# First tile's output weights moved into two projection sections that are loaded again, with its mixing at closer steps and 22 projection units between the gather slots

### What does this kernel compute?

```python
n = rmsnorm(h, norm_mix_g[l])
proj = n @ w_in[l]                       # 1024 -> 6 sections of 512 columns, and 8 gate columns
u, vm, o_pre, i_pre, f_pre, qs, ks_, vs = jnp.split(proj, splits, axis=-1)
ym = mlstm_mixer(u, vm, o_pre, i_pre, f_pre, ...)
ys = stick_breaking_mixer(qs, ks_, vs, sb_norm_g[l], valid)
h = h + jnp.concatenate([ym, ys], axis=-1) @ w_out[l]
n = rmsnorm(h, norm_ffn_g[l])
# peer_ffn: 8 heads, 128 picks for each token; each pick is one row of expert_u and one of expert_v
q = (xt @ w_query).reshape(T, Hh, 2, PEER_HALF)
s = jnp.einsum('thpc,pnc->thpn', q, sub_keys)      # then the top 16 of 128 x 128
act = jax.nn.gelu(jnp.einsum('td,thkd->thk', xt, expert_u[eidx]), approximate=False)
out = jnp.einsum('thk,thkd->td', g * act, expert_v[eidx])
```

### What was edited?

Six units for qs of tiles 3 to 8 go from the front to the slots, and two more v units (tiles 3 and 4) and 2qs come behind the u and ks units of the front, which now holds 30 units; 22 are between slots. w_out for tile 1 is put in the space of qs and so once their units of tile 1 are done; after tile 1's mixing both sections are loaded from w_in again. The steps of tile 1's mixing and of the gates stand closer, folds are placed anew, and qs of later tiles goes through the shared stage buffers.

```diff
 UNITS_A = ([(0, "u"), (1, "u"), ..., (1, "qs"), (1, "so")]
-           + [(T, n) for T in range(2, TILES) for n in ("u", "ks")] + [(T, "qs") for T in range(2, TILES)])
-UNITS_B = [... '2v 2so 2vs 3v 3so 3vs 4v 4so 4vs 5v 6v 7v 8v 5so 5vs 6so 6vs 7so 7vs 8so 8vs'.split()]
-FRONT_B = 3
+           + [(T, n) for T in range(2, TILES) for n in ("u", "ks")])
+UNITS_B = [... '2v 3v 4v 2qs 2so 2vs 3qs 3so 3vs 5v 6v 7v 8v 4qs 4so 4vs 5qs 6qs 7qs 8qs 5so 5vs 6so 6vs 7so 7vs 8so 8vs'.split()]
+FRONT_B = 6
-Q_SECTIONS = ("u", "ks", "qs", "v")
-ACC_FOLDS = 24
+Q_SECTIONS = ("u", "ks", "v", "qs")
+W_OUT_IN = (("qs", "so"), ("so", "vs"))
+ACC_FOLDS = 16
...
-    _at, _by = {0: (0.6, 3), 1: (3.6, 3)}.get(_T, (12.6 + 6 * (_T - 2), 3))
+    _at, _by = {0: (0.6, 3), 1: (3.6, 3)}.get(_T, (12.6 + 4.4 * (_T - 2), 2.4))
...
-for _m, _at in ((0, 22), (3, 22.5), ..., (84, 53.5), (92, 55), (93, 56), (97, 57)):
+for _m, _at in ((0, 21.8), (3, 22.2), ..., (84, 45.6), (92, 47), (93, 48), (97, 49)):
     put(_at + 0.3, ("mix", _m))
-put(57.8, ("rows1", 1))
-put(58.3, ("fold", (0, 4)))
-put(59.5, ("scores", 0))
+put(49.8, ("rows1", 1))
+put(50.2, ("fold", (0, 4)))
+put(51.2, ("scores", 0))
...
-UNIT_SLOTS = dict(zip((4, 9, 13, 17, 21, 25) + tuple(range(26, 86, 5)), UNITS_B[FRONT_B:]))
-FOLD_SLOTS = {at: n for n, at in enumerate([-6, -5, -4, -3, 2, 3, 4, 5, 8, 9, 10, 11]
-                                           + [53,54,58,59,64,65,69,70], 12)}
+UNIT_SLOTS = dict(zip((3, 6, 9, 12, 15, 18, 21, 23, 25, 27, 35, 37, 45, 47, 49, 51, 53, 55, 63, 68, 73, 78), UNITS_B[FRONT_B:]))
+FOLD_SLOTS = {at: n for n, at in enumerate([-6, -5, -4, -3, 31, 32, 33, 34, 41, 42, 43, 44]
+                                           + [59, 60, 61, 62, 67, 72, 77, 82], 12)}
...
             def load_w_out(i, again):
-                n = (("u", "ks"), ("so", "vs"))[again][i]
-                sp.wait_ge(unit_done, ORDINAL[(LAST, n)])
+                n = W_OUT_IN[again][i]
+                sp.wait_ge(unit_done, ORDINAL[(LAST if again else 1, n)])
...
             def load_w_q(i):
                 sp.wait_ge(unit_done, ORDINAL[(LAST, n)])
-                if n in ("u", "ks"):
-                    sp.wait_ge(mixed, 1)
...
-                    if what == (LAST, "ks"):
+                    if what == (1, "so"):
                         load_w_out(0, 0)
                         load_w_out(1, 0)
-                    if what == (LAST, "qs"):
-                        load_w_q(2)
+                    if what == (LAST, "ks"):
+                        load_w_q(0)
+                        load_w_q(1)
...
                 if kind == "mix" and what == 84:
-                    load_w_q(0)
-                    load_w_q(1)
+                    sp.wait_ge(mixed, 1)
+                    for n in W_OUT_IN[0]:
+                        load_section(n)
```

More of the change, by code:

```diff
@@ L122 @@
 UNITS_A = ([(0, "u"), (1, "u"), (0, "ks"), (1, "ks"), (0, "v"), (1, "v"), (0, "vs"), (1, "vs"), (1, "qs"), (1, "so")]
-           + [(T, n) for T in range(2, TILES) for n in ("u", "ks")] + [(T, "qs") for T in range(2, TILES)])
-UNITS_B = [(int(x[0]), x[1:]) for x in '2v 2so 2vs 3v 3so 3vs 4v 4so 4vs 5v 6v 7v 8v 5so 5vs 6so 6vs 7so 7vs 8so 8vs'.split()]
-FRONT_B = 3
+           + [(T, n) for T in range(2, TILES) for n in ("u", "ks")])
+UNITS_B = [(int(x[0]), x[1:]) for x in '2v 3v 4v 2qs 2so 2vs 3qs 3so 3vs 5v 6v 7v 8v 4qs 4so 4vs 5qs 6qs 7qs 8qs 5so 5vs 6so 6vs 7so 7vs 8so 8vs'.split()]
+FRONT_B = 6
 INVERT_AT = 14
@@ L167 @@
 put(21.1, ("load", 1))
-for _m, _at in ((0, 22), (3, 22.5), (5, 23.5), (6, 24), (7, 25), (9, 27), (11, 28), (14, 30), (15, 31), (18, 32), (19, 34), (20, 35), (21, 36), (23, 36.8), (25, 38), (26, 38.5), (29, 40), (30, 40.5), (33, 42), (34, 42.5), (37, 44), (38, 44.5), (71, 46), (75, 48), (76, 49), (77, 51.5), (79, 52), (81, 52.5), (83, 53), (84, 53.5), (92, 55), (93, 56), (97, 57)):
+for _m, _at in ((0, 21.8), (3, 22.2), (5, 23.0), (6, 23.4), (7, 24.2), (9, 25.8), (11, 26.6), (14, 28.2), (15, 29.0), (18, 29.8), (19, 31.4), (20, 32.2), (21, 33.0), (23, 33.64), (25, 34.6), (26, 35.0), (29, 36.2), (30, 36.6), (33, 37.8), (34, 38.2), (37, 39.4), (38, 39.8), (71, 41), (75, 42.7), (76, 43.4), (77, 44), (79, 44.4), (81, 44.8), (83, 45.2), (84, 45.6), (92, 47), (93, 48), (97, 49)):
     put(_at + 0.3, ("mix", _m))
-put(57.8, ("rows1", 1))
-put(58.3, ("fold", (0, 4)))
-put(59.5, ("scores", 0))
[L173 to L180, removed]
+put(49.8, ("rows1", 1))
+put(50.2, ("fold", (0, 4)))
+put(51.2, ("scores", 0))
+put(53, ("fold", (4, 8)))
+put(54, ("soft", 0))
+put(55, ("scores", 1))
+put(57.2, ("picks", 0))
+put(57.3, ("fold", (8, 12)))
+put(58.3, ("scores", 2))
+put(59.6, ("soft", 1))
+put(2 * (len(UNITS_A) + FRONT_B) - 0.5, ("load", 2))
 ITEMS = [x for _, x in sorted(FRONT, key=lambda f: f[0])]
 MIX_STEPS = [x[1] for x in ITEMS if x[0] == "mix"] + [TAIL_AT + AHEAD_AT]
-UNIT_SLOTS = dict(zip((4, 9, 13, 17, 21, 25) + tuple(range(26, 86, 5)), UNITS_B[FRONT_B:]))
-FOLD_SLOTS = {at: n for n, at in enumerate([-6, -5, -4, -3, 2, 3, 4, 5, 8, 9, 10, 11]
-                                           + [53,54,58,59,64,65,69,70], 12)}
+UNIT_SLOTS = dict(zip((3, 6, 9, 12, 15, 18, 21, 23, 25, 27, 35, 37, 45, 47, 49, 51, 53, 55, 63, 68, 73, 78), UNITS_B[FRONT_B:]))
+FOLD_SLOTS = {at: n for n, at in enumerate([-6, -5, -4, -3, 31, 32, 33, 34, 41, 42, 43, 44]
+                                           + [59, 60, 61, 62, 67, 72, 77, 82], 12)}
 LATE = sorted([(at, 0, ("unit", u)) for at, u in UNIT_SLOTS.items()] + [(at, 1, ("fold", n)) for at, n in FOLD_SLOTS.items() if n >= ACC_FOLDS])
@@ L192 @@
     ORDINAL[_u] = 1 + len(ORDINAL)
-STAGED = [u for u in UNITS_A + UNITS_B if u[1] in ("v", "so", "vs")]
+STAGED = [u for u in UNITS_A + UNITS_B if u[1] in ("v", "so", "vs") or u[1] == "qs" and u[0] > 1]
 GATE_STEPS = ("raw", "sums", "rows", "back")
@@ L446, in program @@
         w_sec["gates"] = weights[:, 6 * KC * MIX:KC * D_IN].rearrange("p (k n) -> p k n", k=KC)
-        w_out_at = [weights[:, i * KC * MIX:i * KC * MIX + KC * D].rearrange("p (k n) -> p k n", k=KC) for i in (0, 4)]
+        w_out_at = [[weights[:, SECTIONS.index(n) * KC * MIX:(SECTIONS.index(n) + 1) * KC * MIX].rearrange(
+            "p (k n) -> p k n", k=KC // 2) for n in names] for names in W_OUT_IN]
         q_parts = [weights[:, SECTIONS.index(n) * KC * MIX:(SECTIONS.index(n) + 1) * KC * MIX] for n in Q_SECTIONS]
@@ L842, in store_unit @@
                         k_stored, 16)
-                elif n == "qs":
+                elif n == "qs" and T == 1:
                     sp.dma_start(mix_dram[T][:, 3 * MIX:4 * MIX].rearrange("p (c t) -> p c t", c=4),
@@ L848, in store_unit @@
                     to = {"v": mix_dram[T][:, MIX:2 * MIX], "so": mix_dram[T][:, 2 * MIX:3 * MIX],
-                          "vs": kv_dram[T][:, MIX:2 * MIX]}[n]
+                          "vs": kv_dram[T][:, MIX:2 * MIX], "qs": mix_dram[T][:, 3 * MIX:4 * MIX]}[n]
                     sp.dma_start(to, stage[d % 2]).then_inc(stage_stored[d % 2], 16)
@@ L857, in all_stored @@
                 wait(sp, k_stored, 16 * (T + 1))
-                wait(sp, q_stored, 16 * T)
+                wait(sp, q_stored, 16 * min(T, 1))
             def store_top(T):
@@ L865, in load_w_out @@
             def load_w_out(i, again):
-                n = (("u", "ks"), ("so", "vs"))[again][i]
-                sp.wait_ge(unit_done, ORDINAL[(LAST, n)])
+                n = W_OUT_IN[again][i]
+                sp.wait_ge(unit_done, ORDINAL[(LAST if again else 1, n)])
                 k = KC // 2 * i
-                sp.dma_start(w_out_at[again][:, k:k + KC // 2, :],
+                sp.dma_start(w_out_at[again][i],
                              w_out.rearrange("(k p) n -> p k n", p=P)[:, k:k + KC // 2, :]).then_inc(
@@ L1091, in _ @@
                     store_unit(u)
-                    if u == (LAST, "v"):
-                        load_w_q(3)
+                    if u in ((LAST, "v"), (LAST, "qs")):
+                        load_w_q(Q_SECTIONS.index(u[1]))
                     elif u[0] == LAST:
@@ L1201, in slot_free @@
                     pool.wait_ge(k_stored, 16 * TILES)
-                    pool.wait_ge(q_stored, 16 * LAST)
+                    pool.wait_ge(q_stored, 16)
                 if s == 9:
@@ L1309, in take_unit @@
                     copy(k_stage[T % 2], src4).then_inc(unit_taken, 1)
-                elif n == "qs":
-                    wait(act, q_stored, 16 * (T - 1))
+                elif n == "qs" and T == 1:
                     copy(q_stage[T % 2], src4, SD ** -0.5).then_inc(unit_taken, 1)
@@ L1320, in take_unit @@
                         nc.scalar.activation(stage[d % 2], stage[d % 2], ACT.Exp, scale=-1.0).then_inc(so_ready, 1)
+                    elif n == "qs":
+                        copy(stage[d % 2].rearrange("p (c t) -> p c t", c=4), src4, SD ** -0.5).then_inc(unit_taken, 1)
                     else:
@@ L2237, in project @@
                 if part == 0:
```

(8 more changed lines are left out.)

### What did one profiled run look like?

How to read it: one execution, slowest core, us unless ns; L and a number is a source line. 1 busy time by engine, 2 the same in 40 slices (tenths; PEclk the granted TensorE clock), 3 DMA queues, 4 the chain that set the end, 5 groups by cost and what they waited for, 6 DMA issues and landing times.

```text
span 3151.5 us, 36246 instructions
## 1 busy us (share of the span) xinstructions
PE 2628.6 (83%) x12372; PEld 1671.7 (53%) x12372; DVE 2132.7 (68%) x5237; ACT 792.3 (25%) x1766; POOL 1622.7 (51%) x1567
## 2 busy tenths in 40 slices
PE   8999998656777767777687688665999999899998
PEld 6898644323344344444453453443666666566665
DVE  4441665457979778797887897774677755555655
ACT  2232222112323223232242332784011101000001
POOL 0000356567666666564655565764445564455553
PEclk9999999877888878887888798777999999999999
DMA  7103789899999999998999999999999999999998
GB/s 256 48 28 138 250 307 348 313 391 365 370 388 377 363 380 385 345 376 297 383 340 349 368 380 352 391 378 378 366 373 374 386 402 403 392 401 403 402 401 306
DMA packets 339759, 1075.93 MB, mean 341 GB/s; under 512 B 33972, under 2 KB 74104, under 8 KB 338552
## 3 DMA queue, kind: packets, MB, share of 16 engines
q0 software_dynamic: 221184, 805.40, 66.7%
q1 hardware_dynamic: 118392, 268.21, 22.7%
HBM read 1031.13 MB, written 42.35 MB: 341 GB/s over the span
## 4 chain that ended last, share of the span: by engine, by line
PE 56%; DVE 16%; DMA 12%; issue 6%; ACT 5%; POOL 4%; SPq 0%; DVEq 0%; ACTq 0%; POOLq 0%
PE bank L2177 19%; PE xs_ahead L2177 16%; PE xs L2177 15%; DVE work L1990 6%; PE acc L2177 5%; DMA weights<-u_blocks 4%; DMA work<-expert_u,chosen 3%; POOL work L1240 2%; DVE work L1635 2%; POOL work L1220 2%; DVE work L1643 2%; ACT work L1260 1%; DMA work<-expert_v,idx_v 1%; DMA m_top<-top_dram 1%; DMA out<-y 1%
## 5 line engine op out<-in xcount | busy, mean ns | idle before, releaser
L1220 POOL DMA_INDIRECT work<-expert_u,chosen x716 | 766.3, 1070 | 830.9 <-DVE dots L1990 352.8
L1240 POOL DMA_INDIRECT work<-expert_v,idx_v x516 | 525.4, 1018 | 459.5 <-PE acc L2177 310.0
L1990 DVE CUSTOM_DVE_ANT_0 work<-work,xs 128x1024 f32<-128x1024 f32 x420 | 507.8, 1217 | 52.5 <-DMA work<-expert_u,chosen 20.6
L2177 PE MATMUL bank<-weights 128*128 128x256 f32 x2048 | 470.4, 383 | 39.2 <-DMA weights<-u_blocks 38.7
L2177 PE MATMUL xs_ahead<-work 64*128 64x128 f32 (+3 forms) x1746 | 425.0, 401 | 86.6 <-ACT weights L1260 42.3
L2177 PEld LDWEIGHTS bank<-weights 128*128 128x128 f32 x2048 | 392.9, 192 | 147.6 <-issue 78.7
L1990 DVE CUSTOM_DVE_ANT_0 work<-work 128x1024 f32<-128x1024 f32 x296 | 361.5, 1223 | 156.3 <-DMA work<-expert_u,chosen 151.8
L2177 PE MATMUL acc<-work,lw 128*32 128x512 f32 x2064 | 332.4, 703 | 74.9 <-DMA work<-expert_v,idx_v 68.3
L2177 PEld LDWEIGHTS xs_ahead<-work 128*128 128x128 f32 (+1 forms) x1746 | 260.7, 213 | 242.1 <-issue 203.6
L1635 DVE TENSOR_TENSOR work<-work,weights 128x256 f32<-128x256 f32 x128 | 54.6, 426 | 371.5 <-ACT work L1507 318.4
L2177 PE MATMUL bank<-weights,n2T 128*128 128x256 f32 x1024 | 267.8, 421 | 38.0 <-ACT lw L1260 33.1
(11 more groups left out here) (281 smaller groups left out, 3500.7 us busy)
## 6 DMA issues: line engine op xcount, KB each, us to landing
weights<-u_blocks SPq DMA_DIRECT2D x128, 512.0 KB, 13.1
work<-expert_v SPq DMA_DIRECT2D x128, 512.0 KB, 12.0
work<-kv_dram SPq DMA_DIRECT2D x72, 256.0 KB, 6.7
w_dram<-weights SPq DMA_DIRECT2D x8, 2048.0 KB, 11.0
weights<-w_dram SPq DMA_DIRECT2D x32, 512.0 KB, 17.1
weights<-w_in SPq DMA_DIRECT2D x6, 2048.0 KB, 19.4
work<-expert_u,chosen POOLq DMA_INDIRECT x716, 8.3
mix_dram<-work SPq DMA_DIRECT2D x34, 256.0 KB, 3.5
```

The source lines that it names most:

```text
L1220: pool.indirect_dma_start(out=slot(s), out_offset=None, in_=expert_u, in_offset=bass.IndirectOffsetOnAxis(ap=chosen[:, G % PICKED_HEADS, k ...
L1240: pool.indirect_dma_start(out=slot(s), out_offset=None, in_=expert_v, in_offset=bass.IndirectOffsetOnAxis(ap=picks, axis=0)).then_inc(v_la ...
L1990: nc.vector.tensor_tensor_reduce(slot(s), slot(s), rows, 1.0, 0.0, ALU.mult, ALU.add, dots[:, d:d + 1]).then_inc(dotted, 1)
L2177: return nc.tensor.matmul(out_, lhsT, rhs, start=start, stop=stop, skip_group_check=True)
```

### How fast was the old version?

| what | value |
|---|---|
| profiled execution, its own time | 3153.28 us |
| its span | 3151.5 us |
| TensorE busy | 2628.6 us (83%) |
| VectorE busy | 2132.7 us (68%) |
| GpSimd busy | 1622.7 us (51%) |
| moved by DMA | 1075.93 MB, mean 341 GB/s |
| first gather of expert_u begins | 327.6 us |
| DMA share, 150 to 200 us and 200 to 250 us | 0.06 and 0.09 |

### Did it help?

The edit hardly moved the run time (+0.39%).

| | before | after |
|---|---|---|
| median of 15 runs, us | 3157.7 (3151.15 to 3168.22) | 3170.7 (3163.4 to 3180.45) |
| ratio, with its 95% interval | | 1.0039 (1.0025 to 1.0052) |
| span of the profiled execution, us | 3151.5 | 3169.5 |
| first gather of expert_u, us | 327.6 | 314.4 |
| 61st gather of expert_u (number 60, counted from 0), us | 531.8 | 551.2 |

The change makes the kernel slower by 0.39%, about 12 us. (The 3163.36 us from which the prediction starts is the median of three runs; that of all fifteen is 3157.7.) The first gather does come earlier, but 60 gathers later the kernel is already 19 us behind.

What follows compares the result with a forecast made beforehand. The prediction took TensorE to set the pace in the front. Its terms, -29 + 20 - 7 + 4 = -12 us, gave 3151 us, with 3134 to 3169 us at 8 chances in 10.

Steps and rivals of the forecast that it cites:

- The front shrinks by about 29 us: Front: six qs units out and two v units in save about 29 us; first gather at about 299 us.
- Between the slots about 20 us come back: Slots to 58: moved work adds 14 and 19 us; TensorE's idle time takes part, some 20 us come back.
- w_out for tile 2 lands earlier, minus 7 us: Last unit ends four slots earlier, so most of the 9.1 us wait for w_out goes: minus 7 us.
- Four microseconds of waiting for w_query: First folds close behind u and ks units, w_query queued behind two sections loaded again: 4 us of waiting.
- Beyond slot 85 the shift is carried to the end: After slot 85 the slots are the same and carry the shift to the end.
- The prediction's way to a slower time: Slots 35 to 58 cost full length, closer mixing and w_query (10 us or more) add waits: 3175 us; slower 0.14.

### Why was the prediction wrong?

The prediction was 3151 us, 12 us faster; the kernel became about 12 us slower (ratio 1.0039). The main cause: the front, which lost four units net, became only 13.2 us shorter and not 29, while between the first gather of expert_u (number 0) and gather 60 TensorE was already busy 194 of 204 us, and the 33.0 us of work put there lengthened that stretch by 32.6 us. -13.2 + 32.6 = +19.4 us; 6.6 us came back up to gather 136, and +12.8 us went on to the end. Against the forecast the front is 16 us short in this pair of profiles and the stretch behind it 13 us over.

- **"The front shrinks by about 29 us."** Failed. TensorE's busy time in the front fell by 23.5 us, and its idle time rose by 10.3 us. The price of a unit was right (about 7 us); that the front would stay free of waits was not. Between 100 and 200 us TensorE was never idle before; in the changed kernel it is idle for 9.3 us: 3.0 us waiting for VectorE and 1.7 us for ScalarE in the closer mixing, 1.8 us for another VectorE step, and 2.7 us for m_top, a small load issued behind w_out. With w_out's load put behind the mixing's loads the wait for m_top vanished, and the first gather came 2.6 us earlier. With w_out in its new places, but 34 units in the front and the old mixing steps, only the wait for m_top stood there (8.5 us), and none for VectorE or ScalarE; the closer steps were not tried alone. The granted clock from 50 to 250 us was 0.93, 0.93, 0.97 and 0.97 in 50 us each, against 0.93, 0.97, 1.00 and 1.00 before, which is 5 us of full speed lost, about what the busy time lacks (29 - 23.5). That the lower clock belongs to the change is argued, not shown: one of two other profiles with the old front has a clock as low. First gathers in profiles with the old front came at 327.6, 333.8 and 329.2 us, and with the changed one at 314.4, 312.6 and 314.3 us, so the gain is 13 to 21 us, and 29 in no pair.
- **"Between the slots about 20 us come back."** Failed, by 13 us: 32.6 came back. The added work was sized right, 14 + 19 = 33 us by the prediction's own count, 33.0 us by the rows. Wrong was that half of TensorE's idle time would take work: idle time between gathers 0 and 60 was 10.2 us before and 9.8 after. The prediction read idle time up to 600 us, beyond where the units were added (gather 60 came at 531.8 us), and took it for waits for gathered rows; of the 10.2 us between gathers 0 and 60 only 2.7 were that. These did shrink, to 0.7 us, but with units two slots apart TensorE waited 5.1 us for ScalarE's copies of units and folds where it had been 0.8, and 2.1 us for its copy of idx_v. With two of the units moved behind slot 60 the waits for copies of units and folds fell to 1.9 us, and the stretch from gather 30 to 60 lost 12.7 us for 9.6 us less busy time. With four units of the kernel before doubled in place in slots 31 to 49, which adds no copy, 26.9 us of busy time took 8.6 of 9.5 us of idle time and 18.3 us were paid.
- **"w_out for tile 2 lands earlier, minus 7 us."** Right in kind: the 9.1 us wait is gone, and from gather 80 to 100 the kernel takes 65.2 us and not 70.7. In the kernel with w_out in its new places but the units at their old slots the wait stayed (9.0 us), and that stretch took 70.6 us. The last unit ends three slots earlier (78 and not 81), not four.
- **"Four microseconds of waiting for w_query."** Too high: 0.6 us. TensorE did not wait for the sections loaded again in the changed kernel. With 34 units in the front, where a unit needs such a section sooner, TensorE waited 7.9 us for it.
- **"Beyond slot 85 the shift is carried to the end."** Right: +12.8 us at gather 136, +13.4 at gather 656.

The prediction's way to a slower time, 3175 us, had three parts: units close together cost their whole length, the closer mixing steps make TensorE wait, and 10 us of waiting for w_query. The first two came. The third did not, and the prediction gave the slower side 0.14.

How a unit costs time though TensorE is idle in places: GpSimd's gathers of expert_v wait for TensorE's sums (10.3 and 14.9 us at once near 522 and 547 us), and TensorE's sums wait for those gathers to land (62.1 us from 250 to 800 us, of which 0.7 us between gathers 30 and 60, but 17.1 us between 60 and 80, where that is TensorE's whole idle time). A unit laid in that circle makes it longer. Two units moved from slots 53 and 55 to 65 and 67 took 12.7 us from the stretch before gather 60 and put 14.7 us on the next, where TensorE was idle for a quarter of the time; the kernel's time was the same (ratio 1.0034). Four units of the kernel before, doubled in slots 56 to 74, added 28.9 us of busy time and 15.8 us of length. Taking work out of the changed kernel is no mirror image: with 25 us of matmuls left out in slots 35 to 50 the stretch lost 6.9 us, while the granted clock fell from 1.00 to 0.91 and idle time grew by 9.0 us. The Trainium skill, in "TensorE: Matmul & The Clock Gate", section "HAM oscillation — how this bites in real kernels", describes a TensorE that waits for DMA between short runs of matmuls and so falls to half clock; the trace agrees on a lower clock beside more idle time, with 0.91 where it was idle for 17.3 of 118.6 us against 1.00 where it was idle for 8.3 of 125.5 us. Only 4.7 of those 17.3 us were waits for DMA.

What the relocation of w_out costs by itself: with 34 units in the front and the steps of the kernel before, the kernel took 3177.77 us (ratio 1.0065), with 8.5 us of waiting for m_top and 7.9 us for the section loaded again. The changed kernel's ratio is lower (1.0039; the two intervals just overlap), so the four units between the slots and the closer steps are at most a small gain on that kernel, and against the kernel before they do not pay.

### What carries over to other kernels?

Moving work from a full front behind the first gather pays only as far as the engine is idle there, in the stretch where it is put: take busy and idle time between two marks of the same work (here gathers 0 and 60), not in a round window that reaches beyond, and read what each gap waits for: units close together can bring new waits, here for ScalarE's copies, in place of those they fill. Idle time inside a circle of waits (sum, free slot, gather, landing, sum) is not free room either; 15.8 of 28.9 us added were paid where TensorE was idle for a quarter of the time. A large load moved to an earlier point needs a look at the small loads that then stand behind it.

### What did the runs show of the hardware?

A load of 2 KB (m_top) landed 12.1 us after its issue in the changed kernel, issued at 116.2 us from the same engine that had issued 4 MB of w_out at 109.7 us (12.2 us in the kernel with 34 units in the front). The chain of waits has it:

```profile
116.22 12.09 DMA m_top<-top_dram
```

The Trainium skill says in "DMA: Bandwidth & Descriptors", section "Queues, rings and completion order", that the DMAs of one issuing engine share its rings and that each DMA engine consumes their descriptors in ring order. The trace agrees: with w_out issued behind the small loads, TensorE's wait for m_top (2.7 us) is gone.

That leaving out 25 us of matmuls shortened busy time by only 15.9 us was not expected either: the rest ran at a lower granted clock, 0.91, a mean of stretches at 2.4 GHz and at 1.2 GHz. Over 118.6 us that is some 11 us of full speed lost, an estimate from these two numbers.
